# A decoder layer's preparation stage: order of its loads, and where the first input map is transposed

**Profiler page.** The page is one execution under the profiler, slowest core; times in us unless marked ns, Lnnn a source line. Parts: engine busy times, 40 slices in busy tenths (PEclk is TensorE's granted clock), DMA queues, the critical chain, the costliest instruction groups (busy, mean ns, idle before and its releaser), DMA issues.

```text
span 1407.1 us, 20710 instructions; the slowest of 8 cores (1386.2 to 1407.1 us)
## 1 busy us (share of the span) xinstructions
PE 1195.5 (85%) x7528; PEld 613.2 (44%) x7528; DVE 682.1 (48%) x954; ACT 419.2 (30%) x534; POOL 361.2 (26%) x368
## 2 busy tenths in 40 slices
PE   3889879798689971449999999699999999999994
PEld 2654454545355630234444444344444444444442
DVE  5687748586756555553226444355241142233223
ACT  3570242433443334222223333224121112112111
POOL 4103635343444430002121515023030020011002
PEclk9999999999989955579999999799999999999997
DMA  9636969485926293895333634547354236316002
GB/s 170 151 114 140 122 120 116 81 111 115 124 42 74 41 166 126 209 288 137 131 104 105 225 120 158 187 150 254 121 189 156 90 91 226 133 61 209 30 15 75
DMA packets 42291, 185.59 MB, mean 132 GB/s; under 512 B 5232, under 2 KB 14192, under 8 KB 31600
## 3 DMA queue, kind: packets, MB, share of 16 engines
q0 software_dynamic: 12912, 66.62, 27.2%
q1 hardware_dynamic: 29280, 117.64, 25.6%
HBM read 193.73 MB, written 58.70 MB: 179 GB/s over the span
## 4 chain that ended last, share of the span: by engine, by line
PE 68%; DVE 10%; DMA 9%; issue 4%; POOL 4%; ACT 3%; DVEq 0%; POOLq 0%; ACTq 0%; SPq 0%
PE ps L1045 21%; PE ps L1064 11%; PE ps L763 9%; PE ps L974 8%; PE ps L809 5%; DMA EQ<-escr 3%; PE ps L1014 3%; DMA xin<-x 3%; DMA MQ<-mscr 2%; PE ps L989 2%; PE ps L984 2%; DMA XJ<-x 2%; PE ps L777 2%; PE ps L795 2%; PE ps L959 2%
## 5 line engine op out<-in xcount | busy, mean ns | idle before, releaser
L1045 PE MATMUL ps<-xT,WF 128*128 128x512 bf16 x1408 | 307.9, 381 | 0.4 <-ACT SG L1252 0.2
L1045 PEld LDWEIGHTS ps<-xT,WF 128*128 128x128 bf16 x1408 | 138.3, 98 | 168.7 <-issue 5.3
L763 PE MATMUL ps<-xT,WB 128*128 128x512 bf16 x768 | 190.8, 397 | 0.0
L688 DVE TENSOR_TENSOR AT<-ps,SG 128x512 bf16<-128x512 f32 x88 | 60.9, 692 | 212.1 <-PE ps L1045 200.3
L1064 PE MATMUL ps<-Wdn,AT 128*128 128x512 bf16 x704 | 154.1, 382 | 4.6 <-DVE AT L688 3.4
L1400 POOL TENSOR_TENSOR PRE<-PRE,LN 128x1024 f32<-128x1024 f32 x16 | 37.5, 2344 | 362.3 <-DVE PRE L673 362.3
L1342 POOL TENSOR_SCALAR_AFFINE_SELECT PB<-PB 128x512 bf16<-128x512 bf16 x150 | 101.1, 691 | 112.4 <-ACT PB L1100 112.4
L1100 ACT ACTIVATE PB<-ps 128x512 bf16<-128x512 f32 (+1 forms) x96 | 80.3, 836 | 159.3 <-PE ps L777 158.5
L1252 ACT ACTIVATE SG<-ps 128x512 f32<-128x512 f32 x88 | 52.6, 598 | 223.3 <-PE ps L1045 217.9
L974 PE MATMUL ps<-xT,WG 128*128 128x512 bf16 x512 | 115.7, 379 | 0.0
L763 PEld LDWEIGHTS ps<-xT,WB 128*128 128x128 bf16 x768 | 73.4, 101 | 83.4 <-issue 15.6
(11 more groups left out here) (161 smaller groups left out, 1436.4 us busy)
## 6 DMA issues: line engine op xcount, KB each, us to landing
WF<-ffb SPq DMA_DIRECT2D x44, 1024.0 KB, 6.8
WG<-gtb SPq DMA_DIRECT2D x24, 512.0 KB, 3.5
ffb<-w_ff POOLq DMA_DIRECT2D x11, 1024.0 KB, 41.1
MQ<-mscr SPq DMA_DIRECT2D x4, 2560.0 KB, 22.3
WB<-w_qkv POOLq DMA_DIRECT2D x6, 1536.0 KB, 15.2
XJ<-x POOLq DMA_DIRECT2D x16, 512.0 KB, 3.8
hscr<-HT POOLq DMA_DIRECT2D x16, 512.0 KB, 4.0
XJ<-hscr SPq DMA_DIRECT2D x16, 512.0 KB, 5.2
```

Of the source, the lines that this page charges most:

```text
L688: e.tensor_tensor(out=AT[:, f, :], in0=PS[1 + 2 * (f % 2)], in1=SG[:], op=ALU.mult).then_inc(v_at, 1)
L763: ins = e.matmul(PS[bank], lhsT=WB[it % 2][:, kt, off:off + 128], rhs=xT[:, kt, tc * 512:(tc + 1) * 512], start=(kt == 0), stop=(kt == NKT ...
L1045: ins = e.matmul(PS[2 * (f % 2) + which], lhsT=WF[kk % NWS][:, kt, which, (f % 2) * 128:(f % 2) * 128 + 128], rhs=xT[:, kt, qt * 512:(qt + ...
```

**Old kernel.**

| what | value |
|---|---|
| time, median of 3 runs | 1,412.72 us (1,408.65 to 1,527.7) |
| profiled execution: own time / span of the slowest core | 1,408.67 / 1,407.1 us |
| spans of the 8 cores | 1,386.2 to 1,407.1 us |
| mean granted TensorE clock, core 1 | 0.925 |
| TensorE busy | 1,195.5 us (85%) |
| VectorE busy | 682.1 us (48%) |
| ScalarE / GpSimd busy | 419.2 us (30%) / 361.2 us (26%) |
| first query/key projection starts | 106.03 us |

**Task.**

```python
p = x @ w_in          # [q | k | v (3 groups x 8 heads x 64) | ssm input (512) | gate logits (2 x 1024)]
q, k = apply_rope(q, pos), apply_rope(k, pos)
...
lam = lax.complex(a_re, a_im)
dt = jnp.exp(log_dt)[:, None]
a_bar = jnp.exp(lam * dt)
b_bar = ((a_bar - 1.0) / lam)[..., None] * lax.complex(b_re, b_im)
bu = jnp.einsum("gph,bsgh->bsgp", b_bar, ug)
_, states = lax.associative_scan(combine, (a_seq, bu), axis=1)
y = jnp.einsum("ghp,bsgp->bsgh", lax.complex(c_re, c_im), states).real + d_skip * ug
...
h = layer_norm(DN_ALPHA * x + mix_out)
x = layer_norm(DN_ALPHA * h + (silu(h @ w_ff_gate) * (h @ w_ff_up)) @ w_ff_down)
```

**Change tried.** The S5 parameters come in two transfers (96 small columns first, the large block after them), and waits follow each part. The bias table and `DDG` are loaded last and no longer waited for at the start. Of the first `WB` the value columns are loaded behind the first four x tiles, the query/key columns behind all of x. `Wu` goes ahead of the last two x tiles. The rotary tables are loaded after the second input map is computed, not after `X1`. TensorE transposes four x tiles, not eight, ahead of the first value projection. The function `maps` is split in two; the first quarter's input map is transposed after the sixth value projection, and three chunks, not two, are transposed ahead of the last quarter's maps. ScalarE's and SyncE's programs follow the same order.

```diff
     def dve_prepare(e):
         e.wait_ge(d_prm, 16)
-        e.wait_ge(d_ssmc, 48)
+        e.wait_ge(d_ssmc, 16)
...
         mark(e.reciprocal(out=sc(iDEN), in_=sc(iDEN)))
+        e.wait_ge(d_bc, 16)
         ts(e, BB[0:64], BB[0:64], -1.0, ALU.mult)
...
             e.wait_ge(a_km, q + 1)
+            if q == 0:
+                e.wait_ge(d_ddg, 32)
...
-        def maps(q):
+        def input_map(q):
             e.wait_ge(v_gen, V["ls", q])
...
                 ins.then_inc(p_w1, 1)
+
+        def taps(q):
             e.wait_ge(v_gen, V["xr", q] if q < 2 else max(V["xr", q], V["tap", q - 2]))
...
-        for j in range(8):
+        for j in range(4):
             transpose_x(j)
-        e.wait_ge(d_wqkv[0], 16)
+        e.wait_ge(d_wv0, 16)
         for bp in range(8):
             e.wait_ge(a_xev, 2 * bp + 2)
             values_proj(e, 0, bp)
-            if bp < 4:
-                transpose_x(8 + 2 * bp)
-                transpose_x(9 + 2 * bp)
+            if bp < 6:
+                transpose_x(4 + 2 * bp)
+                transpose_x(5 + 2 * bp)
+            if bp == 5:
+                input_map(0)
+        taps(0)
         e.wait_ge(d_wu, 16)
-        maps(0)
         for s_ in range(16):
             if s_ in (6, 12):
-                maps(s_ // 6)
+                input_map(s_ // 6)
+                taps(s_ // 6)
             ssm_input(s_)
-        chunk_inputs(0)
-        chunk_inputs(1)
-        maps(3)
-        chunk_inputs(2)
+        for q in range(3):
+            chunk_inputs(q)
+        input_map(3)
+        taps(3)
         chunk_inputs(3)
...
-            e.dma_start(out=WB[it % 2][:], in_=w_qkv_d[it]).then_inc(d_wqkv[it % 2], 16)
+            if it:
+                e.dma_start(out=WB[it % 2][:], in_=w_qkv_d[it]).then_inc(d_wqkv[it % 2], 16)
+            else:
+                e.dma_start(out=WB[0][:, :, 0:512], in_=w_qkv_d[0][:, :, 0:512]).then_inc(d_wqkv[0], 16)
...
         for j in range(4):
             load_x(j)
-        load_qkv(0)
+        e.dma_start(out=WB[0][:, :, 512:768], in_=w_qkv_d[0][:, :, 512:768]).then_inc(d_wv0, 16)
+        for j in range(4, 8):
+            load_x(j)
         e.memset(X1[:], 0.0).then_inc(g_zero, 1)
-        e.memset(KSB[:], 0.0).then_inc(g_zero, 1)
-        for j in range(4, 16):
+        for j in range(8, 14):
             load_x(j)
         e.dma_start(out=Wu[:], in_=w_u_d).then_inc(d_wu, 16)
+        for j in range(14, 16):
+            load_x(j)
+        e.memset(KSB[:], 0.0).then_inc(g_zero, 1)
+        load_qkv(0)
...
     def sp_program(e):
-        e.dma_start(out=PRM[:], in_=ssmp_d).then_inc(d_prm, 16)
+        e.dma_start(out=PRM[:, 0:96], in_=ssmp_d[:, 0:96]).then_inc(d_prm, 16)
         e.dma_start(out=ssmc[:, 0:SSMC_W], in_=ssmc_d).then_inc(d_ssmc, 16)
-        e.dma_start(out=bgate[:], in_=bgate_d).then_inc(d_ssmc, 16)
-        e.dma_start(out=DDG[:], in_=ddg_d.rearrange("p (q j h) -> p q j h", q=4, j=2)).then_inc(d_ssmc, 16)
-
-        e.wait_ge(v_gen, V["x1"])
+        e.dma_start(out=PRM[:, 96:SSMP_W], in_=ssmp_d[:, 96:SSMP_W]).then_inc(d_bc, 16)
+        e.dma_start(out=DDG[:], in_=ddg_d.rearrange("p (q j h) -> p q j h", q=4, j=2)).then_inc(d_ddg, 16)
+        e.dma_start(out=bgate[:], in_=bgate_d).then_inc(d_ddg, 16)
+
+        e.wait_ge(v_gen, V["ls", 1])
         e.dma_start(out=cosT[:], in_=cos_d).then_inc(d_rope, 16)
         e.dma_start(out=sinT[:], in_=sin_d).then_inc(d_rope, 16)
...
         store_chunk(0)
         store_chunk(1)
+        store_chunk(2)
         store_maps(3)
-        store_chunk(2)
         store_chunk(3)
```

More of the change, by code:

```diff
@@ L215, in build_program @@
     d_wqkv = sems("d_wqkv", 2)
-    d_wu, d_prm = sem("d_wu"), sem("d_prm")
+    d_wu, d_wv0 = sem("d_wu"), sem("d_wv0")
+    d_prm, d_bc, d_ddg = sem("d_prm"), sem("d_bc"), sem("d_ddg")
     d_w1s, d_wds, d_uls, d_ks, d_es = sems("d_w1s", 2), sems("d_wds", 2), sems("d_uls", 4), sem("d_ks"), sems("d_es", 2)
@@ L1131, in go, with input_map_out @@
             e.activation(out=out, in_=in_, func=func, scale=scale, bias=bias).then_inc(a_gen, 1)
-        def maps_out(q):
+        def input_map_out(q):
             for hb in range(2):
@@ L1139, in maps_out, with taps_out @@
                              func=AF.Copy).then_inc(a_w1, 1)
+        def taps_out(q):
             e.wait_ge(v_gen, V["xr", q])
@@ L1169, in act_prepare @@
         go(PR[:], PKF[:], AF.Sin, scale=-TWO_PI, bias=math.pi / 2)
-        for j in range(2, 8):
+        for j in range(2, 4):
             x_out(j)
@@ L1173, in act_prepare @@
             values_out(e, 0, bp)
[L1174 to L1177, removed]
+            if bp < 6:
+                x_out(4 + 2 * bp)
+                x_out(5 + 2 * bp)
+            if bp == 5:
+                input_map_out(0)
+        taps_out(0)
         for s_ in range(16):
             if s_ in (6, 12):
-                maps_out(s_ // 6)
+                input_map_out(s_ // 6)
+                taps_out(s_ // 6)
             e.wait_ge(p_u, s_ + 1)
@@ L1183, in act_prepare @@
                          func=AF.Copy).then_inc(a_uev, 1)
[L1184 to L1187, removed]
+        for q in range(3):
+            chunk_out(q)
+        input_map_out(3)
+        taps_out(3)
         chunk_out(3)
```

**Estimate beforehand.** The preparation stage, up to the first query/key projection at 106.03 us, was taken as bound first by transfers, then by VectorE. Terms 10.7 + 2.7 + 2.5 = 15.9 us gave 1,396 us from 1,408.7 to 1,412.7, range 1,389 to 1,408.

**After the run.** The edit saved 0.84% of the run time.

The changed kernel takes 1,398.38 us (median), the kernel before 1,410.68 us in the same runs. The ratio is 0.9916 with a 95% interval of 0.9889 to 0.9944: faster by 0.84%, some 12 us. The ratio rests on fast runs alone, while each of the two medians also counts one run of a second, slower state.

A forecast was written before the change was run, and what follows sets the result against it.

The forecast's parts named there:

- That late x is what holds the stage: Preparation stage: full transfer engines at 168 GB/s delay the last x tile to 46.86 us, making TensorE, then VectorE, late.
- The last x tile near 36 to 39 us: x loads: 2 MB net less ahead of the last tile, 12 us at 168 GB/s; value projections end near 47, not 58.
- The two stalls of VectorE, 10.7 us, would go: Before the first output map: VectorE's waits of 9.6 us for the first map's transposition and 1.1 us for ScalarE's copy vanish.
- VectorE's start 2.7 us earlier: Stage start: no wait for the large parameter block; ScalarE's first exponential, done at 8.8 us, allows some 2.7 us earlier.
- The tail 2.5 us shorter: Stage end: with three chunks transposed before the last taps, the 6.0 us of taps and chunk transposes shrink by about 2.5.
- Nearly all carries to the end: Later stages wait on events, so nearly all of 15.9 us reaches the end: 1,408.7 to 1,412.7 before, about 1,396 after.
- The feared loss by a lower granted clock: Long projection stages: TensorE's clock, 0.925 on average, sinks by 0.015, costing some 19 us, ending near 1,416; slower had chance 0.02.
- starting points 4 us apart: Whole-kernel time before the change, taken as 1,408.7 to 1,412.7 us, from which about 1,396 us was forecast.

**Why the prediction was right, and which term was too large.**

The prediction was 1,396 us in a range of 1,389 to 1,408, 15.9 us of gain; 1,398.38 us were measured, some 12 us of gain.

**The main cause, stated outright.** The gain comes from taking the two rotary tables (2,048 KB) out of the stretch in which x lands. In the kernel before, with the load of the tables moved behind the second input map and nothing else changed, the stage ended at 100.1 us instead of 105.9 and the kernel took 0.9933 of its time. In the changed kernel with the tables put back, 7.0 of the stage's 10.0 us were lost. The ratio was then 0.9984 (0.9949 to 1.0019), a gain that can't be told from none; six of those seven runs lay some 4 us under the kernel before, which fits the 3.0 us that the stage kept. The new map order adds to it: 4.1 us of the stage on top of the new loads, but only 1.8 alone.

**That late x is what holds the stage: right.** The prediction held that x, delayed by transfers, keeps TensorE late and TensorE then VectorE. With the map order changed alone, x came no earlier and VectorE's two waits stayed at 11.7 us (10.7 before); with the tables late alone, the last x tile came 5.9 us earlier (51.74 to 45.86 us) and the end of the stage 5.8.

**The last x tile near 36 to 39 us: wrong, and the term that was mis-sized.** It was transposed at 46.3 us, against 51.7 before, 5.4 us earlier instead of the estimated 12. The value projections, expected to end near 47 us, ended at 54.0 on the slowest core. There are three errors in it:

- The starting point. The prediction took 46.86 us for the last tile's transposition in the kernel before, and the row it rests on is called so. That was the last tile for which TensorE *waited*: two more had landed by the time TensorE came to them and were transposed up to 51.5 us on that core.

```profile
50.62 1.06 PE L821 MATMUL ps<-ident,xin 128*128 128x128 bf16 x16
```

- The price, which is the term that was mis-sized. The estimate took 168 GB/s, the rate of loads that cast float32 to bf16, for all of the 2,048 KB net. The query/key columns taken out and Wu put in are 1,024 KB of cast loads each and cancel if a byte of either costs the same, so the net is the tables, and these are not cast. Putting the tables back measured 6.8 us for the last x tile, that is 2,048 KB at some 310 GB/s (an estimate), and 6.8 us lie near the 5.4 measured.
- The place of Wu. The prediction counted its 1,024 KB as one item of a sum of bytes. They were ahead of just the two last tiles, TensorE stood idle for 5.0 us, and moving Wu behind x let the last tile come 6.4 us earlier (39.9 us), the projection 5.9 us earlier (90.1 us) and the time fall to 1,392.52 us. The loss was not needed: TensorE then waited for Wu on two of the eight cores, 0.5 and 1.5 us.

**The two stalls of VectorE, 10.7 us, would go: half right.** They shrank to 6.1 us on the slowest core (1.6 for the first map, 4.5 for ScalarE's copy of the first output map), and were gone with Wu behind x. It cost nothing more, because in the changed kernel VectorE no longer ends the stage: TensorE does, from the last x tiles through the S5 input. A sum of waits of one engine is worth only what the next engine in line lets through, and the stage won 10.0 us, not 15.9.

**VectorE's start 2.7 us earlier: right in the start, empty in the sum.** In the changed kernel it started 6.5 us earlier, then waited 5.0 us for ScalarE's sines, which stand behind the evacuation of the second x tile in ScalarE's program. The first output map was done at 43.6 us instead of 45.3, and as VectorE isn't on the chain of the changed kernel, that didn't shorten the stage. Two runs with the old map order say the same: with the tables late alone VectorE started at 13.2 us on the slowest core, with all the changed loads at 4.8, and the query/key projection started at 100.1 us in both.

**The tail 2.5 us shorter, by transposing three chunks and not two ahead of the last taps: right.** From the start of the last S5 product to the projection it went from 12.6 to 10.1 us, and to 10.0 with the map order alone.

**Nearly all carries to the end: as far as the runs show.** The stage won 10.0 us, the whole kernel some 12. The feared loss by a lower granted clock did not come: over the eight cores of the profiled executions it is 0.929 before and 0.926 after, a fall by 0.003 where 0.015 was feared, and 0.928 in two other executions of the changed kernel.

**The number: in part luck.** The sum gave 15.9 us and the stage won 10.0. The forecast still lies 2.4 us from the median, because "about 1,396" was counted from starting points 4 us apart and because some 2 us were won behind the stage, for which no cause is known. With Wu behind x the stage won 15.9 us (105.92 to 90.05 us).

**Why a load on another queue delays x.** The tables go through SyncE's queue and x through GpSimd's, and the tables still cost x 6.8 us. The Trainium skill, "DMA: Bandwidth & Descriptors", section "Issuing engines are not separate DMA queues", says that transfers issued from different engines run on the same 16 transfer engines and interleave; the traces agree. Within GpSimd's queue, Wu moved from ahead of the last two tiles to behind them let the last of them come 6.4 us earlier. The same page of the Trainium skill, section "Two DMAs through the same engine are not ordered", says that within one queue of one transfer engine the pieces of work start in order, though a later one may end its writing before an earlier one has; the 6.4 us agree with the order of the starts.

**What to carry to other kernels.**

When the transfer engines are full, list the loads by the time at which the first consumer needs each of them, and issue them in that order: a table needed at about 100 us had no place ahead of a tile needed at 45, and the same holds for Wu ahead of the last two tiles, which the change brought in anew. Price a load by the rate of its own kind, and look at each tile's landing, not at a sum of bytes. Before summing the waits of an engine, ask which engine is next in line: when one is relieved, the gain ends where the other becomes the limit.

**What was not expected of the hardware.**

Cast and plain loads differ by a factor of almost two if priced by the bytes that arrive. Moving Wu's 1,024 KB (bf16, from 2,048 KB of float32) shifted the last x tile by 6.4 us, some 160 GB/s as written; the tables' 2,048 KB (float32, not cast) shifted it by 6.8 us. Counted by the bytes that are read, the two are alike: 2,048 KB in 6.4 and 6.8 us, some 330 and 310 GB/s. In the kernel before, where TensorE came to the last tiles only after they had landed, the tables' move shifted the last tile by 5.9 us, some 360 GB/s. All these prices are estimates, from bytes and shifts. That the read side is the limit fits them, and was not tested by itself. The Trainium skill, "DMA: Bandwidth & Descriptors", section "Where 436 GB/s comes from", gives some 358 GB/s as the limit of the main memory for each core; the prices by bytes read lie about there, those by bytes written do not.

A short idle of TensorE cost more than its own length. After the 5.0 us without work ahead of tile 14 in the changed kernel the granted clock is 0.50 from 44.5 to 49.5 us, the lower of the two levels of 1.2 and 2.4 GHz, which makes the mean of 0.72 in the window from 40 to 50 us. The eight transposes of that tile took 1.01 us, while those of tiles 12 and 13, sixteen of them, took 1.06 at a clock of 1.00; the sixteen of the first map took 1.91 us, against 1.06 for the second. With Wu behind x, the window from 40 to 50 us shows 1.00.

The cores of one execution differ by more than the change is worth. Before, with the same program on each:

```profile
core 1: 1407.1 us, clock 0.925
...
core 5: 1386.2 us, clock 0.935
```

Core 1 ended 20.9 us after core 5, yet it had started its first projection only 2.0 us later (105.8 and 103.8 us). Nearly all of it arises behind the stage, together with a mean clock that is lower by 0.010, which is why the stage was judged by its own end and not by the spans.
